# Expert mixers of a diffusion trunk: half of the token tiles computed dense, half gathered beside them

## What was changed

`peer` is written anew. Of the six tiles of layer 0, tiles 0, 4 and 5 are gathered and 1, 2 and 3 are dense; of the four of layer 1, 0 and 1 are gathered and 2 and 3 dense.

- Scores of keys are computed in three passes (the first gathered tile, the dense tiles, the other gathered tiles); the query weights are streamed once for each pass in place of being held.
- For the dense tiles a matrix of gates (token x expert) is built: for each token POOL writes one-hot rows times the gate, DVE one-hot rows, PE multiplies the two, ACT copies the result, and it goes to DRAM and is read back in chunks.
- Then 128 blocks of 128 experts follow: PE multiplies the block's u (loaded whole, 512 KB) with the dense tiles, ACT takes gelu, POOL multiplies by the gates, PE multiplies with the block's v (512 KB) and accumulates in PSUM over all blocks.
- The gathered picks are spread over building and blocks. POOL issues them into a ring of 6 slots, DVE takes the dot, ACT computes gelu and times gate, and DVE adds weight x v row to an accumulator in SBUF; PE has no part in them.
- The stream `h` is kept in DRAM meanwhile, since its space holds the blocks' u (2 slots) and v (4 slots).

`NB` is 128, `R` 6, `NE` 8 nd, `EARLY1` 8 in layer 0 and 4 in layer 1, `AFTER_CAND` 4, `IN_GROUPS` 10, `SEARCH2` 8 and 4; `bank` is all of PSUM.

```diff
+class PeerPlan:
+    def __init__(self, layer):
+        self.nt = NT if layer == 0 else NTX
+        self.GT = [0, 4, 5] if layer == 0 else [0, 1]
+        self.DT = [1, 2, 3] if layer == 0 else [2, 3]
+        self.ng, self.nd = len(self.GT), len(self.DT)
+        self.SEQ = [self.GT[0]] + self.DT + self.GT[:0:-1]
+        self.passes = [[0], list(range(1, 1 + self.nd)), list(range(1 + self.nd, self.nt))]
+        self.units = [(p, m, 4 // len(self.passes[p])) for p in range(3)
+                      for m in range(0, 2 * PH, 4 // len(self.passes[p]))]
+        self.first = [[u[0] for u in self.units].index(p) for p in range(3)] + [len(self.units)]
...
+    def early_total():
+        return EARLY1 + 2 * AFTER_CAND + nd * IN_GROUPS
+    def upto(j):
+        return min(plan.total, early_total() + -(-(plan.total - early_total()) * (j + 1) // 122))
...
-            def gathers(tile, last):
...
+            issued = [0]
+            def issue(count):
+                for p in range(issued[0], min(count, plan.total)):
+                    g, k = divmod(p, PICKS)
                     if k == 0:
+                        pool.wait_ge(S["idx"], g + 1)
+                    if p >= R:
+                        pool.wait_ge(S["acc"], p - R + 1)
                     nc.gpsimd.indirect_dma_start(
+                        ring[:, p % R, :], None, core.dram[f"uv{layer}"],
+                        bass.IndirectOffsetOnAxis(ap=idx[:, g % 2, k:k + 1], axis=0)).then_inc(landed[p % R], 16)
+                    issued[0] = p + 1
+            def weighted_hot(d, q):
+                n = 32 * d + q
+                if q == 0:
+                    pool.wait_ge(S["pT"], d + 1)
+                if n >= 2:
+                    pool.wait_ge(S["G"], n - 1)
+                for t in range(4):
+                    at = 4 * q + t
+                    last = nc.gpsimd.tensor_scalar(hotA[:, n % 2, t, :], iota128, pT[:, d % 2, 0, at:at + 1],
+                                                   pT[:, d % 2, 2, at:at + 1], ALU.is_equal, ALU.mult)
+                last.then_inc(S["hotA"], 1)
+            def weigh_block(j):
+                pool.wait_ge(S["gelu"], j + 1)
+                pool.wait_ge(s_G[(j // 8) % 2], 16 * (j // 16 + 1))
+                if j >= 3:
+                    pool.wait_ge(S["V"], j - 2)
+                g = G[(j // 8) % 2].rearrange("p (e j t) -> p e j t", j=8, t=16)[:, :, j % 8, :]
+                nc.gpsimd.tensor_tensor(W[:, j % 3, :].rearrange("p (e t) -> p e t", t=16),
+                                        gelus[:, j % 4, :].rearrange("p (e t) -> p e t", t=16), g,
+                                        ALU.mult).then_inc(S["W"], 1)
+            pool.wait_ge(S["iota"], 32)
+            pool.wait_ge(S["added"], nt)
+            pool.wait_ge(S["mixed"], nt)
+            issue(R)
+            issue(EARLY1 + 2 * AFTER_CAND - 2 + R)
+            done = EARLY1 + 2 * AFTER_CAND
+            for d in range(nd):
+                for q in range(32):
+                    weighted_hot(d, q)
+                    if q % 3 == 2:
+                        done += 1
+                        issue(done - 2 + R)
+            pool.wait_ge(S["G"], 32 * nd)
+            for j in range(NB):
+                weigh_block(j)
+                issue(upto(j) - 3 + R)
+            issue(plan.total)
...
+            def load_u(j):
+                if j >= 2:
+                    sp.wait_ge(S["S"], j - 1)
+                sp.dma_start(u_slot[j % 2], uT[j]).then_inc(s_u[j % 2], 16)
+            def load_v(j):
+                if j >= 4:
+                    sp.wait_ge(S["V"], j - 3)
+                sp.dma_start(v_slot[j % 4], vb[j]).then_inc(s_v[j % 4], 16)
+            def load_G(c):
+                if c >= 2:
+                    sp.wait_ge(S["W"], 8 * (c - 1))
+                src = gd[0:NE].rearrange("e p (c w) -> c p e w", w=P)
+                sp.dma_start(G[c % 2].rearrange("p (e w) -> p e w", w=P), src[c]).then_inc(s_G[c % 2], 16)
...
+            for e in range(NE):
+                sp.wait_ge(S["Ge"], 4 * (e + 1))
+                sp.dma_start(gd[e], pieces[:, e % 2].rearrange("p j t -> p (j t)")).then_inc(s_piece[e % 2], 16)
+            for i in range(2):
+                sp.wait_ge(s_piece[i], 16 * (NE // 2))
+            for c in range(2):
+                load_G(c)
+            for j in range(2, NB):
+                load_u(j)
+                if j + 2 < NB and j >= 2:
+                    load_v(j + 2)
+                if j % 8 == 4 and 2 <= j // 8 + 1 < NB // 8:
+                    load_G(j // 8 + 1)
...
+            def weigh(count):
+                for p in range(weighed[0], min(count, plan.total)):
+                    g, k = divmod(p, PICKS)
+                    act.wait_ge(S["dot"], p + 1)
+                    nc.scalar.activation(acts[:, g % 2, k:k + 1], dots[:, g % 2, k:k + 1], ACT.Gelu).then_inc(S["act"], 1)
+                    act.wait_ge(S["act"], p + 1)
+                    nc.scalar.activation(wts[:, g % 2, k:k + 1], acts[:, g % 2, k:k + 1], ACT.Copy,
+                                         scale=gate[:, g % 2, k:k + 1]).then_inc(S["w"], 1)
...
+            def gelu_block(j):
+                act.wait_ge(S["S"], j + 1)
+                if j >= 4:
+                    act.wait_ge(S["W"], j - 3)
+                nc.scalar.activation(gelus[:, j % 4, :], bank_s(j)[:, 0:nd * P], ACT.Gelu).then_inc(S["gelu"], 1)
...
-            def diagonals(tile, g):
-                n = tile * (PICKS // GROUP) + (g + 1)
-                dve.wait_ge(S["gelu"], n)
-                dve.wait_ge(S["free"], tile * PICKS + (g * GROUP + RING - (DIAGS - 1) * GROUP))
-                for j in range(GROUP):
-                    k = g * GROUP + j
-                    last = nc.vector.tensor_scalar(diag[:, g % DIAGS, j, :], core.ident[:], acts[:, k:k + 1],
-                                                   gate_cur[:, k:k + 1], ALU.mult, ALU.mult)
-                last.then_inc(S["diag"], 1)
...
+            def hot(d, q):
+                n = 32 * d + q
+                if q == 0:
+                    dve.wait_ge(S["pT"], d + 1)
+                if n >= 2:
+                    dve.wait_ge(S["G"], n - 1)
+                nc.vector.tensor_tensor(hotB[:, n % 2], iota128.unsqueeze(1).to_broadcast([P, 4, P]),
+                                        pT[:, d % 2, 1, 4 * q:4 * q + 4].unsqueeze(2).to_broadcast([P, 4, P]),
+                                        ALU.is_equal).then_inc(S["hotB"], 1)
+            def add_pick():
+                p = summed[0]
+                g, k = divmod(p, PICKS)
+                a = acc[g % 2][:]
+                v = ring[:, p % R, D:2 * D]
+                dve.wait_ge(S["w"], p + 1)
+                if k == 0:
+                    if g >= 2:
+                        dve.wait_ge(s_store[g % 2], 16 * (g // 2))
+                    nc.vector.tensor_scalar(a, v, wts[:, g % 2, 0:1], None, ALU.mult).then_inc(S["acc"], 1)
+                else:
+                    dve.wait_ge(S["acc"], p)
+                    nc.vector.scalar_tensor_tensor(out=a, in0=v, scalar=wts[:, g % 2, k:k + 1], in1=a,
+                                                   op0=ALU.mult, op1=ALU.add).then_inc(S["acc"], 1)
+                summed[0] = p + 1
...
+            def picks(count):
+                while dotted[0] < min(count, plan.total):
+                    dot()
+                    if dotted[0] >= 2:
+                        add_pick()
...
+            for n in range(first[1], first[2]):
+                search(n)
+                picks((n + 1 - first[1]) // 2)
+            found_wait(first[2] - 1)
+            route_dense(0)
+            picks(EARLY1 + AFTER_CAND)
+            route_dense(1)
+            picks(EARLY1 + 2 * AFTER_CAND)
+            done = EARLY1 + 2 * AFTER_CAND
+            for d in range(nd):
+                for q in range(32):
+                    hot(d, q)
+                    if q % 3 == 2:
+                        done += 1
+                        picks(done)
+                if d == 0 and nd == 3:
+                    route_dense(2)
+            for j in range(NB):
+                if j % 2 == 0 and j // 2 < SEARCH2:
+                    search(first[2] + j // 2)
+                for g in range(1, ng):
+                    if 0 <= j - CAND2[g] < 13:
+                        if j == CAND2[g]:
+                            found_wait(NU - 1)
+                        route_gathered(g, ng - 1 - g, nd + g, j - CAND2[g])
+                picks(upto(j))
+            picks(plan.total)
+            while summed[0] < plan.total:
+                add_pick()
...
+            def build_G(d):
+                for q in range(32):
+                    n = 32 * d + q
+                    pe.wait_ge(S["hotA"], n + 1)
+                    pe.wait_ge(S["hotB"], n + 1)
+                    if n >= 4:
+                        pe.wait_ge(S["Ge"], n - 3)
+                    for t in range(4):
```

(252 more changed lines are left out.)

603 lines of the change are left out of this document (287 added, 316 removed).

## What the kernel has to compute

```python
def _peer(x, w_q, sub_keys, u, v):            # u, v: 16384 x 1024, f32
    def one(xb):                              # 128 tokens
        qh = (xb @ w_q).reshape(128, 8, 2, 128)
        s = jnp.einsum('thpd,hpnd->thpn', qh, sub_keys)
        s1, i1 = lax.top_k(s[:, :, 0], 16)
        s2, i2 = lax.top_k(s[:, :, 1], 16)
        cand = (s1[..., :, None] + s2[..., None, :]).reshape(128, 8, 256)
        sc, ci = lax.top_k(cand, 16)
        e = take_along_axis(i1, ci // 16) * 128 + take_along_axis(i2, ci % 16)
        gate = jax.nn.softmax(sc, axis=-1)
        act = gelu(jnp.einsum('thkd,td->thk', u[e], xb))
        return jnp.einsum('thk,thkd->td', gate * act, v[e])
```

## The kernel as it stood

| | before |
|---|---|
| time, median of 3 runs | 4826.28 us (4816.02 to 4832.52) |
| span of the profiled execution | 4828.4 us |
| PE busy | 3819.3 us, 79% |
| DVE busy | 3211.2 us, 67% |
| POOL busy | 1885.2 us, 39% |
| ACT busy | 628.1 us, 13% |
| DMA | 1463.37 MB, 1342.26 MB of it by the software queue of the gathers |

### Profiler output for the unedited kernel

One profiled execution on the slowest core, in us unless ns is written; L12 is line 12 of the kernel. 1 busy time (PEld: TensorE's weight loads), 2 busy tenths in 40 slices (PEclk: granted clock), 3 DMA queues, 4 the chain that ended last, 5 costly groups with the idle time before them and its releaser, 6 DMA issues. The chain is left out here.

```text
span 4828.4 us, 44201 instructions
## 1 busy us (share of the span) xinstructions
PE 3819.3 (79%) x13810; PEld 2119.5 (44%) x13810; DVE 3211.2 (67%) x6947; ACT 628.1 (13%) x1655; POOL 1885.2 (39%) x1529
## 2 busy tenths in 40 slices
PE   6966698897797797797797777788797787787776
PEld 4866585553252352352352222657352352343222
DVE  5878676568658659659668655243758668668665
ACT  2333332000000000000000000242000000000000
POOL 4235364043343444444444443310244444444443
PEclk8988899999999999999999999889899999999999
DMA  3100156299999999999999999112599999999998
GB/s 123 62 31 1 41 193 241 82 414 366 392 400 367 389 412 365 391 410 360 400 408 360 415 421 403 53 41 92 223 407 351 393 402 360 398 394 379 418 421 348
DMA packets 259083, 1463.37 MB, mean 303 GB/s; under 512 B 23408, under 2 KB 80688, under 8 KB 92976
## 3 DMA queue, kind: packets, MB, share of 16 engines
q0 software_dynamic: 184320, 1342.26, 69.0%
q1 hardware_dynamic: 73680, 115.50, 7.0%
q10 hardware_dynamic: 864, 3.15, 0.2%
HBM read 1458.62 MB, written 2.20 MB: 303 GB/s over the span
## 5 line engine op out<-in xcount | busy, mean ns | idle before, releaser
L1896 PE MATMUL peer_acc<-ring,peer_diag 128*128 128x512 f32 x5120 | 2482.1, 633 | 731.3 <-DVE peer_diag L1749 684.4
L1763 DVE CUSTOM_DVE_ANT_0 ring<-ring,peer_f_cur 128x1024 f32<-128x1024 f32 x1280 | 1565.0, 1225 | 1032.3 <-DMA ring<-in_uv,peer_idx_cur 1002.5
L1516 POOL DMA_INDIRECT ring<-in_uv,peer_idx_cur x1280 | 1444.0, 1128 | 1970.8 <-PE peer_acc L1896 1779.1
L1896 PEld LDWEIGHTS peer_acc<-ring,peer_diag 128*128 128x128 f32 x5120 | 982.5, 201 | 2123.5 <-issue 1084.7
L1570 ACT ACTIVATE peer_acts<-peer_dots 128x2 f32<-128x2 f32 x640 | 130.2, 203 | 3247.6 <-DVE peer_dots L1763 3247.5
L1749 DVE TENSOR_SCALAR peer_diag<-ident,peer_acts,peer_gate_cur 128x128 f32<-128x128 f32 x1280 | 383.5, 342 | 3.4 <-ACT peer_acts L1570 3.4
L1869 PEld LDWEIGHTS peer_stage<-peer_rows,peer_wq 128*128 128x128 f32 x2560 | 310.8, 194 | 71.3 <-issue 59.1
L1869 PE MATMUL peer_stage<-peer_rows,peer_wq 128*128 128x128 f32 x2560 | 312.2, 277 | 9.1 <-DMA peer_wq<-in_wq 8.7
L133 POOL TENSOR_TENSOR att_adalow<-att_ada,att_adahigh 128x1280 fp32r<-128x1280 f32 x40 | 147.2, 3681 | 72.8 <-DVE att_adahigh L129 72.8
L133 POOL TENSOR_TENSOR proj_wL<-proj_wf,proj_wH 128x1024 fp32r<-128x1024 f32 x38 | 95.6, 2521 | 199.8 <-DVE proj_wH L129 199.8
L1501 POOL COPY peer_idx_cur<-peer_idx_next 128x64 uint32<-128x64 uint32 x20 | 5.4, 269 | 381.2 <-DVE peer_idx_next L1729 381.0
(11 more groups left out here) (237 smaller groups left out, 3173.8 us busy)
## 6 DMA issues: line engine op xcount, KB each, us to landing
att_ada<-in_ada_w SPq DMA_DIRECT2D x40, 1024.0 KB, 5.1
ring<-in_uv,peer_idx_cur POOLq DMA_INDIRECT x1280, 10.1
peer_wq<-in_wq SPq DMA_DIRECT2D x16, 1024.0 KB, 13.6
proj_wf<-in_wf SPq DMA_DIRECT2D x31, 512.0 KB, 3.4
mod_ada<-in_ada_w SPq DMA_DIRECT2D x8, 1024.0 KB, 6.1
ring<-in_wo SPq DMA_DIRECT2D x16, 512.0 KB, 11.3
peer_rows<-modr SPq DMA_DIRECT2D x13, 512.0 KB, 8.8
proj_wf<-in_wt SPq DMA_DIRECT2D x7, 512.0 KB, 4.3
```

The lines of the kernel that those rows point to most:

```text
L1516: nc.gpsimd.indirect_dma_start(ring[:, k % RING, :], None, core.dram[f"uv{layer}"], bass.IndirectOffsetOnAxis(ap=idx_cur[:, k:k + 1], axis ...
L1763: nc.vector.tensor_tensor_reduce(slot, slot, f_cur[:], 1.0, 0.0, ALU.mult, ALU.add, dots[:, k:k + 1]).then_inc(S["dot"], 1)
L1896: last = nc.tensor.matmul(acc[:, half * 512:half * 512 + 512], diag[:, (k // GROUP) % DIAGS, k % GROUP, :], ring[:, k % RING, D + half * 5 ...
```

## Forecast, written ahead of the run

DMA was taken to bound the kernel before; 450 + 1370 + 290 + 985 + 25 for tails = 3120 us, plus 35 for a later start, against 3350 saves 195; 100 taken back for coupling gives 4730 us, range 4560 to 4960.

## Timing with the edit

The edit cost 10.8% of the run time.

The changed kernel takes 5345.95 us (median of four runs, 5330.22 to 5358.79) against 4827.93 us before (4816.02 to 4832.52): a ratio of 1.108, 95% interval 1.1059 to 1.11.

The account below looks back on a forecast made before the run.

Parts of the forecast that it names:

- What bounded the kernel before: Both expert stages of the kernel before: the DMA bounds them, at a share of 0.98 and 0.97 and 392 GB/s.
- 2.6 us a pick: Gathers of the kernel before: a pick brings 1.05 MB and takes about 2.6 us, a tile some 335 us.
- 3350 us for the ten tiles: Gather stretches of the kernel before, both layers: ten tiles at some 335 us each take 3350 us.
- The blocks of layer 0: Layer 0's 128 blocks: PE is tighter at 10.7 us a block, 1370 us, against 1310 us of DMA.
- The blocks of layer 1: Layer 1's 128 blocks: DMA is tighter at 386 MB, 985 us, against PE's 7.1 us a block, 915 us.
- The chunk reads of gates: Layer 0's blocks: gates enter only as 25 MB of the 513 MB that take 1310 us at the old rate.
- The building: Gate matrix made ahead of the blocks: 96 and 64 steps in the two layers, estimated at 2 us each.
- The way ahead of the blocks: First gather to first block, with score passes, dense routing and gate matrix: about 450 us in layer 0, 290 in layer 1.
- The later start: Ahead of the expert stages: the gathers start later than before, which costs 35 us.
- The allowance of 100 us for coupling: Blocks: 100 us taken back from the 195 us saving, for four coupled in-order engines with both resources near their limits.
- The way to the other side: Building and blocks: slow POOL one-hots and coupling give 3 us steps, 11.8 and 8.8 us blocks, 4960 us; slower has chance 0.28.
- the sum without the allowance: Both expert stages: 3120 us plus 35 for the later start, against 3350 before, 195 us less.

## Looking back

### Why the prediction was wrong

The forecast was a faster kernel, 4730 us with a range of 4560 to 4960; it took 5345.95 us. The main cause is that the u tables of the blocks are asked for too late. With three slots for u in place of two (v three in place of four), and the loads of v moved back in the queue, the kernel took 4898.9 us instead of 5345.95, 447 us less; 279 of these came with v's loads moved back alone. The second cause is the one-hot rows on POOL, which moved to DVE made it 5146.94 us, 199 less. Both together gave 4715.99 us, under the 4827.93 of before.

- **What bounded the kernel before.** The forecast said the DMA, at a share of 0.98. That stands: DVE, which waits for each pick, was idle for 1002.5 us until one landed. But the forecast took 2.6 us a pick and 3350 us for the ten tiles. A pick of 1.05 MB at 392 GB/s is 2.7 us, and the tiles took 2057 + 1362 = 3419 us. With its own rate carried through, the forecast would have been a saving 70 us larger.
- **The blocks of layer 0, put at 1370 us by PE's time.** They took 1567, from the first value product to the end of the last. The size of the term was right for PE: with three u slots the blocks took 1320 us, PE 1312 of them busy. What failed is the step that took the blocks as the larger of PE's and the DMA's time. SP issues the loads of u, v and the gate chunks in one order. A load of u stands there behind a load of v that waits for a value product, so it goes out with 10 us left in layer 0, and lands in 10.7 (median). With v's load moved back by one block, and no other edit, the kernel took 5067.13 us and these blocks 1430.
- **The blocks of layer 1, put at 985 us by the DMA.** They took 1190, for the same reason: a block needs 7.1 us of PE (914 us over 128 blocks), so a u load has one product of each kind, 7.1 us, to land in, and its median landing is 9.7. With three slots they took 1002, with the DMA share at 0.96.
- **The chunk reads of gates, counted by their bytes alone.** Read in 512-byte pieces, one of layer 0 lands in 19.7 us, and the u load behind it takes up to 17.5 us to issue. Laid out so that a chunk is read in long runs, they land in 12.5 us and the kernel took 5244.38. This too reaches the time through the wait for u. With three slots and the pieces as small, PE's wait in layer 0's blocks fell from 203 to 4 us, but in layer 1's 81 us stayed, all behind chunk reads.
- **The building, 96 and 64 steps estimated at 2 us.** Mis-sized: four POOL operations of 1.02 us make a step of 4.1 us; in layer 0 POOL spent another 31 us on issuing gathers and 28 on waiting. The stretches took 453 and 284 us where the forecast had 192 and 128. It gave no working for the 2 us. Carried down by width, the two-input products of before (1.06 us at 384, 1.31 at 512) would give about 0.56 us at 128, an estimate, and 2.2 us for four. The one-hot operation is of another kind: 0.78 us undisturbed, 1.02 in the mean.
- **The way ahead of the blocks, 450 and 290 us.** It was 668 and 431 (first dot to first value product). The error is the building's, 261 and 156 us over; the rest of the way (scores and routing) took 215 and 147 us, less than the 258 and 162 that the forecast leaves for it. The later start, put at 35 us in all, was 36 and 30 in the two layers.
- **The allowance of 100 us for coupling.** It was put on engines that wait for each other with PE and the DMA near their limits, and named no wait. The blocks lost 197 and 205 us against the sum with neither full (DMA share 0.84 and 0.83, PE busy for 87 and 80% of the time); the loss came from when the u loads were issued.
- **The way to the other side.** It named slow one-hot operations and slow blocks, with steps of 3 us, blocks of 11.8 and 8.8 us and 4960 us; steps of over 4 us and blocks of 12.2 and 9.3 us made it worse. Its price was also added up too low: against the sum without the allowance, its steps cost 160 us more and its blocks 281, which makes about 5070 us.
- **The number of the mended kernel.** With three u slots and the one-hot rows on DVE the kernel took 4715.99 us, near the 4730 of the forecast. That is luck: its buildings still took 350 and 212 us against 192 and 128, and the allowance, the under-priced kernel before and the rest of the way erred to the other side.

Two more rows of POOL in the kernel before (busy us, mean ns of one), beside its 384-wide product (L749, 1.06 us):

```profile
L1108 POOL TENSOR_TENSOR att_xc<-ring,att_cos 128x512 f32<-128x512 f32 x15 | 19.6, 1310 | 104.4 <-DMA att_winf<-in_consts 51.2 <-DVE ring L1188 50.7 <-DVE ring L1197 2.4
L1501 POOL COPY peer_idx_cur<-peer_idx_next 128x64 uint32<-128x64 uint32 x20 | 5.4, 269 | 381.2 <-DVE peer_idx_next L1729 381.0
```

The Trainium skill's page "SBUF — State Buffer" says, in "SBUF: two separate sides", that a DVE operation with two SBUF inputs and a GpSimd operation that reads SBUF exclude each other for a whole instruction. The traces fit that: POOL's one-hot operation is 0.78 us in the median and up to 2.67, and DVE's accumulation in the same stretch takes 1.57 us, against 1.28 once the one-hot rows have left POOL. No run separates this lock from other causes of the longer ones. The Trainium skill's page "GPSIMD Engine Reference" ("Key points") has DVE about twice as fast in elementwise work. The traces agree: the same one-hot operation took 0.34 us on DVE and 0.78 on POOL, 2.3 times.

### What to carry to other kernels

A stream in slots is not costed by bytes and bandwidth alone. For each load, count the time from the moment it can be issued, by its slot and by what stands before it in its queue, to the moment its user wants it, and compare that with the landing time under load; here 10 us stood against 10.7 in one layer and 7.1 against 9.7 in the other, and one slot and the order of the queue decided 447 us. Where one engine issues several streams, a load that waits must not stand ahead of one that could go. And a stage of many small operations is costed by the measured time of that very operation on its engine, times their number: here 640 operations were worth 649 us of POOL. A row of another kind, scaled by width, is only a guess.

### What had not been expected of the hardware

- On POOL the kind of operation counted for more than its width. The 128-wide one-hot operation (a comparison and a product with per-partition scalars) took 0.78 us at the least, as much as a 256-wide product of two inputs (0.77 in the mean). Those products do grow with width: 1.06 us at 384, 1.31 at 512; and a 64-wide copy took 0.27. How much of the 0.78 us is fixed no run shows, since the operation ran in one width.
- A DMA of 1.5 MB in 3072 pieces keeps the queue that issues it: the next load in the queue took 8.6 to 17.5 us to issue, where the median is 0.43. With the same bytes read in long runs no load took over 1.6 us.
- The granted clock of PE was 0.50, its 1.2 GHz level, in both buildings, where PE was busy for 43 and 46% of the time, and 1.00 in layer 0's blocks once they ran without stalls; the building was POOL's all the same, since it shrank once POOL was relieved.
- Streams and gathers side by side reached 385 GB/s at a share of 0.97, nearly the 392 of gathers alone: here loads in 4 KB rows beside gathers in 8 KB rows cost the DMA hardly any rate.
